# The first expert's gate and up sums in the down projection's banks, and its inner rows turned after the second expert's gate

### What is the reference?

```python
for e in range(N_EXPERTS):                       # 16 experts, D_MODEL 1024, D_EXPERT 512
    hdn = jax.nn.silu(jnp.matmul(xf, w_gate[e])) * jnp.matmul(xf, w_up[e])
    y = y + comb[:, e:e + 1] * jnp.matmul(hdn, w_down[e])
```

### Which lines change?

The first expert's gate and up sums go to `S[:, 1, :]`, which holds the down sums otherwise. In TensorE's step 1 the turn of the first expert's inner rows (`turn_mid(0, 1)`) stands between the second expert's gate and up. VectorE's `split_lo` of the second expert's first gate piece stands ahead of the first expert's `mid`. ScalarE's order stays.

```diff
+        first_gate_ps, first_up_ps = S[:, 1, 0:512], S[:, 1, 512:1024]
...
-            act.activation(silu, gate_ps, ACT.Silu).then_inc(silu_ok, 1)
+            act.activation(silu, first_gate_ps, ACT.Silu).then_inc(silu_ok, 1)
             split_hi(FIRST_GU + 4)
             split_hi(FIRST_GU + 5)
             midt_copy(0, 1)
...
-            def mid_of(par, at):
+            def mid_of(par, at, up=up_ps):
                 dve.wait_ge(silu_ok, at)
                 dve.wait_ge(piece_used, up_used(at - 1))
-                dve.tensor_tensor(mid, up_ps, silu, ALU.mult).then_inc(mid_ok, 1)
+                dve.tensor_tensor(mid, up, silu, ALU.mult).then_inc(mid_ok, 1)
...
             xgt_rest(1, 2)
-            mid_of(0, 1)
             split_lo(FIRST_GU + 4)
+            mid_of(0, 1, first_up_ps)
             split_lo(FIRST_GU + 5)
             midt_rest(0, 1)
             step(1, 1, first=True)
...
             def step_of(s, par, last=False):
                 first = (s - 1) * 12 + 2 * (FIRST_GU + 4)
 
-                pe.wait_ge(silu_ok, s)
-                pe.wait_ge(mid_ok, s)
-                gate_up(s, par, first)
+                if isinstance(s, int) and s == 1:
+                    gate_up(s, par, first, (0, 1))
+                    turn_mid(0, 1)
+                    gate_up(s, par, first, (2, 3))
+                else:
+                    pe.wait_ge(silu_ok, s)
+                    pe.wait_ge(mid_ok, s)
+                    gate_up(s, par, first)
...
-            gate_up(0, 0, 2 * FIRST_GU, (0, 1))
+            first_banks = first_gate_ps, first_up_ps
+            gate_up(0, 0, 2 * FIRST_GU, (0, 1), first_banks)
             turn_rows(1, 16, 2)
-            gate_up(0, 0, 2 * FIRST_GU, (2, 3))
-            turn_mid(0, 1)
+            gate_up(0, 0, 2 * FIRST_GU, (2, 3), first_banks)
             step_of(1, 1)
```

More of the change, by code:

```diff
@@ L2007, in mids_of, with gate_half @@
                 return mid_t(flat_hi, par)[:, k, :], mid_t(flat_lo, par)[:, k, :]
-            def gate_half(par, j, half):
+            def gate_half(par, j, half, banks=(gate_ps, up_ps)):
                 w = half_view(w_hi, j, half, "gate"), half_view(w_lo, j, half, "gate")
-                dst = gate_ps if j < 2 else up_ps
+                dst = banks[j // 2]
                 for kk in range(2):
@@ L2025, in down_half, with gate_up @@
                 return last
-            def gate_up(s, par, halves, pieces=(0, 1, 2, 3)):
+            def gate_up(s, par, halves, pieces=(0, 1, 2, 3), banks=(gate_ps, up_ps)):
                 if pieces[0] == 0:
@@ L2035, in gate_up @@
                         pe.wait_ge(piece_lo, halves + (2 * j + half + 1))
-                        gate_half(par, j, half).then_inc(piece_used, 1)
+                        gate_half(par, j, half, banks).then_inc(piece_used, 1)
             def down(s, par, halves):
```

### What did one profiled run look like?

The page is one execution under the profiler, slowest core; times in us unless marked ns, Lnnn a source line. Parts: engine busy times, 40 slices in busy tenths (PEclk is TensorE's granted clock), DMA queues, the critical chain, the costliest instruction groups (busy, mean ns, idle before and its releaser), DMA issues.

```text
span 638.2 us, 10695 instructions
## 1 busy us (share of the span) xinstructions
PE 613.2 (96%) x3652; PEld 506.5 (79%) x3652; DVE 449.4 (70%) x630; ACT 420.6 (66%) x752; POOL 101.9 (16%) x157
## 2 busy tenths in 40 slices
PE   7999999999999999999899999999999999999994
PEld 6997897888788877788787888888888888888751
DVE  5433345334444457656868999999999999999946
ACT  6923545454476565556437888888888888888735
POOL 5312322212200000000142110011111111000044
PEclk9999999999999999999999999999999999999998
DMA  8972542201120131019579999999999999999247
GB/s 293 293 257 88 203 165 101 67 1 67 67 67 18 67 114 69 2 62 397 201 211 274 395 399 399 397 398 400 401 400 399 396 396 397 400 400 404 82 150 279
DMA packets 67574, 152.76 MB, mean 239 GB/s; under 512 B 3636, under 2 KB 15964, under 8 KB 67536
## 3 DMA queue, kind: packets, MB, share of 16 engines
q1 hardware_dynamic: 58544, 121.71, 52.8%
q0 software_dynamic: 8976, 30.54, 13.0%
q10 hardware_dynamic: 16, 0.00, 0.0%
HBM read 135.96 MB, written 17.62 MB: 241 GB/s over the span
## 4 chain that ended last, share of the span: by engine, by line
PE 86%; DVE 6%; ACT 4%; issue 2%; DMA 2%; DVEq 0%; POOLq 0%; POOL 0%; ACTq 0%
PE S L1685 13%; PE S L1687 13%; PE S L1686 13%; PE PJ L1685 10%; PE PJ L1687 9%; PE PJ L1686 9%; PE S L1824 4%; PE PJ L1993 2%; PE PO L1864 2%; PE TX L1846 2%; PE PO L1868 2%; PE S L1746 1%; PE S L2123 1%; ACT w_hi L936 1%; PE TX L2000 1%
## 5 line engine op out<-in xcount | busy, mean ns | idle before, releaser
L1685 PE MATMUL S<-w_hi,act_hi 128*128 128x512 f32 x384 | 152.4, 397 | 3.2 <-DVE act_lo L1569 1.1
L1687 PE MATMUL S<-w_hi,act_lo 128*128 128x512 f32 x384 | 149.7, 390 | 0.0
L1686 PE MATMUL S<-w_lo,act_hi 128*128 128x512 f32 x384 | 149.4, 389 | 0.0
L1591 DVE TENSOR_TENSOR w_lo<-raw,w_hi 128x1024 fp32r<-128x1024 f32 x90 | 108.6, 1222 | 7.3 <-ACT w_hi L1181 3.0
L1181 ACT ACTIVATE w_hi<-raw 128x1024 fp32r<-128x1024 f32 x90 | 95.4, 1060 | 19.0 <-PE S L1687 19.0
L1685 PEld LDWEIGHTS S<-w_hi,act_hi 128*128 128x128 f32 x384 | 72.2, 188 | 18.1 <-issue 2.0
L1687 PEld LDWEIGHTS S<-w_hi,act_lo 128*128 128x128 f32 x384 | 72.1, 188 | 15.2
L1686 PEld LDWEIGHTS S<-w_lo,act_hi 128*128 128x128 f32 x384 | 72.2, 188 | 13.9
L1685 PE MATMUL PJ<-w_hi,act_hi 128*128 128x256 f32 (+1 forms) x224 | 75.5, 337 | 0.7 <-DVE w_lo L1267 0.4
L1267 DVE TENSOR_TENSOR w_lo<-raw,w_hi 128x1024 fp32r<-128x1024 f32 x40 | 51.9, 1316 | 25.9 <-ACT w_hi L936 25.6
L1686 PE MATMUL PJ<-w_lo,act_hi 128*128 128x256 f32 (+1 forms) x224 | 70.1, 313 | 0.0
(11 more groups left out here) (270 smaller groups left out, 1058.7 us busy)
## 6 DMA issues: line engine op xcount, KB each, us to landing
raw<-in_w_down_dram SPq DMA_DIRECT2D x31, 1024.0 KB, 14.6
attn_buf<-in_w_gate_dram SPq DMA_DIRECT2D x16, 1024.0 KB, 14.8
raw<-in_w_in_dram SPq DMA_DIRECT2D x11, 1024.0 KB, 14.5
raw<-in_w_gate_dram SPq DMA_DIRECT2D x9, 1024.0 KB, 13.2
raw<-in_w_up_dram SPq DMA_DIRECT2D x9, 1024.0 KB, 13.0
attn_buf<-in_w_up_dram SPq DMA_DIRECT2D x8, 1024.0 KB, 14.5
v_buf<-in_w_up_dram SPq DMA_DIRECT2D x8, 1024.0 KB, 13.9
slot_rows<-rows POOLq DMA_DIRECT2D x15, 512.0 KB, 7.0
```

Of the source, the lines that this page charges most:

```text
L1591: dve.tensor_tensor(w_lo[:, b, :], raw_half(m, half), w_hi[:, b, :].bitcast(F32), ALU.subtract).then_inc(piece_lo, 1)
L1685: pe.matmul(dst, lh, rh, start=start, stop=False)
L1686: pe.matmul(dst, lh, rl, start=False, stop=False)
L1687: return pe.matmul(dst, ll, rh, start=False, stop=stop)
```

### What were the times without the change?

| | |
|---|---|
| median of 3 runs | 639.03 us (638.76 to 639.65) |
| the profiled execution's own time | 639.81 us |
| its span in the profile | 638.2 us |
| TensorE busy (matmuls) | 613.2 us, 96% |
| VectorE, ScalarE busy | 449.4 us (70%), 420.6 us (66%) |
| granted TensorE clock, mean | 0.994 of full speed |

### Did it help?

New time over old: 1.0027, so close to no change.

| | before | after |
|---|---|---|
| median, 22 runs each, same chips | 640.03 us (638.76 to 642.17) | 641.51 us (639.36 to 644.42) |
| ratio after to before | | 1.0027, 95% interval 1.0017 to 1.0037 |
| the profiled execution's own time, span | 639.81 us, 638.2 us | 640.36 us, 638.7 us |
| TensorE busy | 613.2 us | 612.8 us |
| granted clock of the profiled execution | 0.994 | 0.996 |

The changed kernel is slower by 1.7 us (1.1 to 2.4) by the ratio. The kernel before, 639.03 us in three runs, has a median of 640.03 us in 22.

The account below looks back on a forecast made before the run. TensorE was taken to set the pace, a matmul about every 0.227 us. The seam loses 2.2 us and gains about 3.5, net +1.2 to +1.4; 1.3 on 639.03 us gave 640.3 us, range 639.5 to 641.0.

Parts of the forecast that it names:

- The gap ahead of the gate goes: Between the first two experts: TensorE's 2.23 us gap vanishes, and the second gate's 24 matmuls run from 339.91 to about 345.35.
- A chain of transposes, copy, high part and w_lo comes behind the gate: Between second gate and up: transposes 0.66, copy 0.60, high part 1.06, w_lo 1.15, hand-overs in series; gap about 3.5 us.
- Nothing later is slack for TensorE: After the seam: TensorE has no later slack, so the end of the kernel moves by +1.2 to +1.4 us.
- The way to the other side: At the seam: up's high parts ready despite the turn, 0.5 of 2.23 us remains, 637.3 us; over 0.2% faster had chance 0.05.
- the base term of the sum: Whole kernel: the time before the change, 639.03 us, to which the seam's net loss was added.
- the clock behind a gap: At the seam: no term for it; gaps counted only by length, 2.2 us lost and about 3.5 us gained.

### Why was the prediction wrong in its time and right about the waits?

**Main cause of the outcome.** The change takes away a gap of 2.23 us in TensorE's stream between the first and the second expert, and puts one of 3.59 us behind the second gate, since ScalarE's order has the copy of the turned inner rows ahead of the high parts of the second up's weights. The net is 1.26 us of the measured 1.7 (ratio 1.0027, 1.0017 to 1.0037), read in the profiles over the stretch from the first expert's first gate matmul to the second's first up matmul: 19.68 us before, 20.94 us after. With ScalarE's copy and VectorE's rest of the turned rows moved behind the splits of the up's weights, and all else as changed, this stretch fell to 17.68 us and the kernel took 638.35 us beside 640.19 us of the kernel before. With the new banks alone the stretch stayed 19.68 us.

**The gap ahead of the gate goes.** The prediction had the gate's matmuls follow the first up without a pause. The trace shows so: they stand about 0.227 us apart up to the transposes at 344.36 us, and no wait ahead of them is left.

**A chain of transposes, copy, high part and w_lo comes behind the gate.** The prediction summed it to some 3.5 us from the turn to the up; it was 3.59: transposes at 344.36, copy at 345.00, high part at 345.49, w_lo at 346.57, up at 347.95. Its net of 1.2 to 1.4 us stands against 1.26 in the profile, or 1.41 farther down the loop. ScalarE waited 4.83 us ahead of its copy, and the high parts began only behind it, though with the copy moved behind them three were done before the turn. The Trainium skill says the same of the queues: on "PSUM — Partial Sum Buffer", section "Engine vs sequencer instructions", ScalarE's and VectorE's queues are strictly first in, first out; this trace agrees.

**Nothing later is slack for TensorE.** Right as far as the loop was followed: the aligned difference of 1.26 us at the up has not shrunk near 583 us, where it is 1.41. When 2.0 us were gained at the seam in place of lost, 1.89 us of them were left there, and the time fell by 2.1 us (0.8 to 3.5; ratio 0.9967, 0.9946 to 0.9987).

**The way to the other side**, that ScalarE has the up's high parts ready in spite of the turn, at 637.3 us, did not come about, as its order was not changed. With its copy moved behind these high parts the kernel came out 2.1 us below the kernel before; the prediction had 1.7 us for it.

**What failed: the base term of the sum, and the range around it.** The prediction added 1.3 us to 639.03 us, the median of three runs, for 640.3 us and 639.5 to 641.0. The kernel before has a median of 640.03 us over 22 runs, the three among them, and single runs from 638.76 to 642.17. This 1.0 us and 0.2 us more make 641.51. The range had no room for it. The three numbers had looked tight (638.76 to 639.65), and the profile held a reason for doubt: between 317 and 321 us, where TensorE waits for gathered rows, the granted clock was 0.62. In that profile 60 transposes there took 8.38 us and in that of the changed kernel 6.75 us, and the first gate matmul came 0.98 us later. That is one such source and not the only one. Over eight profiled executions of all the kernels the first gate matmul began between 326.56 and 330.17 us, in part because the gathered rows came later, and the part behind the turn near 583 us took 54.2 to 56.0 us; both lie outside the change. Which of these set the first three runs low stays open.

**What was put at nothing without a reason: the clock behind a gap.** The prediction priced a gap at its length. With VectorE's order put back, so that two gaps stood at the seam, the kernel took 5.6 us more than before where the waits come to 3.6. In the profiled execution TensorE's matmuls were 0.43 us apart in place of 0.227 for a while behind each gap, the level of 1.2 GHz in place of 2.4, and lost 1.6 us each time. The Trainium skill, "TensorE: Matmul & The Clock Gate", section "Wait — 56ns, not 53.3ns?", gives 426.7 ns for 512 columns at the lower clock, and the trace agrees; for the higher it gives 215.7 ns, where this trace has 227 and decides. In the changed kernel itself a repeat gave a mean clock of 0.9917 against 0.9942 with its gap filled by idle transposes, and 642.44 against 641.32 us, so a part of the loss beyond 1.26 us is probably clock in some of its executions. In the first comparison it can't be much: the mean clock of these 22 runs was 0.9941, and only two of them had 0.990 or less. How large a part of the 1.7 us it is, stays open: the half of a microsecond in question is below what the runs resolve, whose interval (1.1 to 2.4 us) holds 1.26 as it stands.

### What carries over to other kernels?

When work is moved on one engine, walk every other engine's order past the new place: an instruction that used to be served early now stands in front of others that were ready, and their latencies come in series. Here the same move made on ScalarE and VectorE, with their work on the turned rows behind the up's splits, turned +1.7 us into -2.1 us. And put a forecast on a base of many runs, or widen its range by their spread, above all where a profile shows the clock lower in a stretch of waiting. What a change costs at its own place is read far more sharply between two fixed instructions on either side of it: 255.13 us from the first gate matmul to the turn near 583 us in the kernel before, and 255.13 us again with the new banks alone, while the runs' times spread over more than 3 us.

### What did the runs show of the hardware that was not expected?

- With two gaps at the seam, of 2.24 and 3.59 us and with 7.15 us of matmuls between them, the granted clock fell behind both (0.58 from 344.4 to 348 us, 0.78 from 352 to 356), and cost 1.6 us each time in the profiled execution. Behind the single gap of 3.59 us it did not fall in the two executions that were profiled, and neither did it in the kernel before, whose gap of 2.23 us has four transposes in it. Behind a wait of 2.96 us for gathered rows, in another profile, it was 0.66 from 325 to 330 us.
- In the 11 repeated runs of the changed kernel the time follows the mean clock: 0.988 and 0.989 go with 644.4 to 644.9 us, 0.996 with 639.6 to 640.6 us. Over 640 us a mean clock lower by 0.008 is by estimate 5.1 us of full clock, and 4.5 us were measured. It is not so of every kernel: of the 29 runs of the kernel before, those with 0.997 took from 638.7 to 641.4 us, and those with 0.992 from 639.4 to 640.5 us.
- 22 transposes of 128 x 128 whose result nobody reads took 2.57 us in the gap and left the next matmul where it was (stretch 20.95 against 20.92 us).
